# A streaming encoder layer on eight cores: the bfloat16 copy of x made by a ScalarE cast in place of a second load

### What is the reference?

```python
def in_proj(x, pos, w_in):
    p = jnp.einsum('btd,de->bte', x, w_in)
    rq, rk, rv, rg, sq, sk, sv = jnp.split(p, PROJ_OFFSETS, axis=-1)
    ...

def post_block(x, mix, w_out, ln1_w, ln1_b, w_up, w_down, ln2_w, ln2_b):
    x = layer_norm(ALPHA * x + jnp.einsum('btm,md->btd', mix, w_out), ln1_w, ln1_b)
    h = jnp.square(jax.nn.relu(jnp.einsum('btd,df->btf', x, w_up)))
    return layer_norm(ALPHA * x + jnp.einsum('btf,fd->btd', h, w_down), ln2_w, ln2_b)

    # prompt (8 streams x 2048 frames, 1024 wide); the sample frames go the same way
    rq, rk, rv, rg, sq, sk, sv = in_proj(xp, pos_p, w_in[l])
    o_ret, s_fin = retention_prompt(rq, rk, rv)
    mix = jnp.concatenate([retention_out(o_ret, rg, ret_gn_w[l]), swa_prompt(sq, sk, sv, swa_sinks[l])], axis=-1)
    xp_new = post_block(xp, mix, w_out[l], ...)
```

### What does the change do?

The second load is taken out for steps 3 to 16 (0 to 2 keep it). SyncE loads the float32 rows three steps ahead in place of two, with three semaphores in place of two. At the end of its step s ScalarE casts the rows of step s + 3 from `yacc` to `xb`, and the transpose of `xb` waits for that cast.

```diff
+        d_x = [sem("d_x%d" % i) for i in range(3)]
...
+        def n_xf(s):
+
+            return 16 * (s // 3 + 1) + (16 if s % 3 == 0 else 0)
...
+            def x_cast(s):
+                act.wait_ge(d_x[s % 3], n_xf(s))
+                act.wait_ge(d_xT[s % 2], 16 * (s // 2))
+                act.copy(xb[s % 2][:, :], yacc[:, s - 1, :]).then_inc(a_xb, 1)
+
...
                 if nxt:
                     gate_tanh(s + 1)
+                if s + 3 < NS:
+                    x_cast(s + 3)
                 if 3 <= s < 10:
                     x1_cast(X1_ORDER[s - 3])
...
             def residual(s):
...
-                dve.wait_ge(d_x[s % 2], n_x(s))
+                dve.wait_ge(d_x[s % 3], n_xf(s))
...
             for s in range(NS):
                 nxt = s + 1 < NS
-                if 1 <= s < NS - 2:
-                    load_xb(s + 2)
                 state_scale(s)
...
-                    sp.dma_start(out=yacc[:, t, :], in_=xp[t * 128:(t + 1) * 128, :]).then_inc(d_x[s % 2], 16)
+                    sp.dma_start(out=yacc[:, t, :], in_=xp[t * 128:(t + 1) * 128, :]).then_inc(d_x[s % 3], 16)
...
             def x_transpose(s):
                 R, i = rows_of(tile_of(s)), s % 2
-                sp.wait_ge(d_xb[i], n_x(s))
+                if s < 3:
+                    sp.wait_ge(d_xb[i], n_x(s))
+                else:
+                    sp.wait_ge(a_xb, s - 2)
...
             load_x(0)
             load_x(1)
+            load_x(2)
...
             for s in range(NS - 1):
+                if s + 3 < NS:
+                    load_x(s + 3)
                 if s + 2 < NS:
                     load_rtab(s + 2)
-                    load_x(s + 2)
                 if 1 <= s < NS - 2:
                     x_transpose(s + 2)
```

More of the change, by code:

```diff
@@ L309, in pair @@
             return [sem(name + "%d" % i) for i in range(2)]
-        d_rtab, d_xb, d_xT, d_x, d_qkT, d_sq, d_PT, d_mr, d_ms, d_st, d_rets = (pair(n) for n in (
-            "d_rtab", "d_xb", "d_xT", "d_x", "d_qkT", "d_sq", "d_PT", "d_mr", "d_ms", "d_st", "d_rets"))
+        d_x = [sem("d_x%d" % i) for i in range(3)]
+        d_rtab, d_xb, d_xT, d_qkT, d_sq, d_PT, d_mr, d_ms, d_st, d_rets = (pair(n) for n in (
+            "d_rtab", "d_xb", "d_xT", "d_qkT", "d_sq", "d_PT", "d_mr", "d_ms", "d_st", "d_rets"))
         d_os, d_ck, d_ckT, d_cv, d_kvs, d_kvp, d_retp, d_y = (sem(n) for n in (
@@ L325, in build_nc @@
             "p_proj", "p_sc", "p_o", "p_kv", "p_ss", "p_pv", "p_op", "p_up", "p_dn"))
-        (a_gcol, a_wo, a_sq, a_V, a_kvf, a_v, a_th, a_Sb, a_ex, a_sexp, a_lnn, a_x1bf, a_hr, a_n2) = (sem(n) for n in (
-            "a_gcol", "a_wo", "a_sq", "a_V", "a_kvf", "a_v", "a_th", "a_Sb", "a_ex", "a_sexp", "a_lnn", "a_x1bf",
+        (a_gcol, a_wo, a_sq, a_V, a_kvf, a_v, a_th, a_Sb, a_ex, a_sexp, a_lnn, a_xb, a_x1bf, a_hr, a_n2) = (sem(n) for n in (
+            "a_gcol", "a_wo", "a_sq", "a_V", "a_kvf", "a_v", "a_th", "a_Sb", "a_ex", "a_sexp", "a_lnn", "a_xb", "a_x1bf",
             "a_hr", "a_n2"))
```

### What does the profiler show before the change?

One profiled execution on the slowest core, in us unless ns is written; L12 is line 12 of the kernel. 1 busy time (PEld: TensorE's weight loads), 2 busy tenths in 40 slices (PEclk: granted clock), 3 DMA queues, 4 the chain that ended last, 5 costly groups with the idle time before them and its releaser, 6 DMA issues.

```text
span 917.1 us, 14271 instructions; the slowest of 8 cores (892.7 to 917.1 us)
## 1 busy us (share of the span) xinstructions
PE 755.9 (82%) x4272; PEld 368.4 (40%) x4272; DVE 403.4 (44%) x949; ACT 256.6 (28%) x578; POOL 438.3 (48%) x521
## 2 busy tenths in 40 slices
PE   1358688787988886739979999999999999988980
PEld 0123244343444443315434444544445544544430
DVE  0124487766878877303111122111221112477786
ACT  0122644434444444213221111211112121133312
POOL 6222377655767668533533423433234332255655
PEclk9678899999999999779998999999999999999996
DMA  9999776879687769671277505520054200021113
GB/s 114 161 214 198 151 125 118 127 116 162 125 136 132 143 109 96 91 115 41 47 70 114 92 1 69 69 46 1 1 69 69 46 1 1 1 76 69 46 46 138
DMA packets 151674, 81.37 MB, mean 89 GB/s; under 512 B 111856, under 2 KB 139536, under 8 KB 151600
## 3 DMA queue, kind: packets, MB, share of 16 engines
q1 hardware_dynamic: 120080, 49.33, 28.8%
q0 software_dynamic: 31520, 31.13, 23.9%
HBM read 71.44 MB, written 9.47 MB: 88 GB/s over the span
## 4 chain that ended last, share of the span: by engine, by line
PE 51%; DMA 16%; SPq 10%; issue 7%; POOL 7%; DVE 6%; ACT 2%; POOLq 0%; DVEq 0%; ACTq 0%
PE pb L588 23%; PE pb L570 21%; DMA swaT<-o_sb 4%; PE pb L384 3%; DMA PT<-P 3%; DMA xb<-xp 3%; DMA yacc<-ck 3%; SPq L1430 2%; PE pb L543 2%; DMA qkT<-qk_tm 2%; SPq L1400 2%; DMA skT<-sqk_tm 1%; DMA x1T<-x1bf 1%; SPq L1417 1%; POOL qk_tm L1112 1%
## 5 line engine op out<-in xcount | busy, mean ns | idle before, releaser
L1301 POOL TENSOR_TENSOR hT<-hr 128x384 bf16<-128x384 bf16 (+2 forms) x160 | 156.5, 984 | 261.5 <-ACT hr L752 251.0
L384 PE MATMUL pb<-WA,xT 128*128 128x512 bf16 (+3 forms) x816 | 191.3, 384 | 52.6 <-DMA WA<-w_in 23.0
L570 PE MATMUL pb<-x1T,WA 128*128 128x384 bf16 (+2 forms) x1120 | 208.4, 347 | 16.3 <-ACT hr L752 14.9
L752 ACT ACTIVATE hr<-pb 128x384 bf16<-128x384 f32 (+2 forms) x160 | 82.2, 517 | 357.7 <-PE pb L570 342.0
L1005 DVE TENSOR_TENSOR yacc<-yacc,pb 128x512 f32<-128x512 f32 (+1 forms) x102 | 69.3, 686 | 199.4 <-PE pb L588 199.4
L570 PEld LDWEIGHTS pb<-x1T,WA 128*128 128x128 bf16 x1120 | 110.7, 100 | 111.9 <-issue 27.8
L384 PEld LDWEIGHTS pb<-WA,xT 128*128 128x128 bf16 (+1 forms) x816 | 78.8, 103 | 140.9 <-issue 80.7
L588 PE MATMUL pb<-WB,hT 128*128 128x512 bf16 (+1 forms) x544 | 121.1, 383 | 3.5 <-DVE yacc L1005 3.5
L588 PE MATMUL pb<-WA,hT 128*128 128x512 bf16 (+1 forms) x544 | 119.3, 379 | 0.0
L588 PEld LDWEIGHTS pb<-WB,hT 128*128 128x128 bf16 (+1 forms) x544 | 53.3, 98 | 69.2 <-issue 7.7
L588 PEld LDWEIGHTS pb<-WA,hT 128*128 128x128 bf16 (+1 forms) x544 | 53.0, 98 | 64.0 <-issue 1.0
(11 more groups left out here) (126 smaller groups left out, 734.7 us busy)
## 6 DMA issues: line engine op xcount, KB each, us to landing
yacc<-xp SPq DMA_DIRECT2D x16, 512.0 KB, 5.4
y_p<-yacc SPq DMA_DIRECT2D x16, 512.0 KB, 2.6
WA<-w_up POOLq DMA_DIRECT2D x14, 512.0 KB, 8.0
WA<-w_in POOLq DMA_DIRECT2D x5, 1024.0 KB, 29.8
xb<-xp POOLq DMA_DIRECT2D x16, 256.0 KB, 5.3
WA<-w_down POOLq DMA_DIRECT2D x8, 512.0 KB, 7.8
WB<-w_down POOLq DMA_DIRECT2D x8, 512.0 KB, 6.0
yacc<-w_out POOLq DMA_DIRECT2D x1, 2048.0 KB, 40.9
```

Of the source, the lines that this page charges most:

```text
L384: ins = pe.matmul(PB[BANK[name]][0:R, 0:c1 - c0], lhsT=xT[s % 2][:, kc, 0:R], rhs=w_in_sb(name)[:, kc, :], start=(kc == 0), stop=(kc == 7))
L570: ins = pe.matmul(PB[up_bank(fc)][:, 0:ncol], lhsT=wup(bi, fc // 2)[:, kc, fc % 2 * 128:fc % 2 * 128 + 128], rhs=x1T[b][:, kc, :], start=( ...
L752: act.activation(hr[n % 2][:, 0:ncol], PB[up_bank(fc)][:, 0:ncol], AF.Relu).then_inc(a_hr, 1)
L1301: TT(hT[u % 2][:, fc, 0:ncol], hr[n % 2][:, 0:ncol], hr[n % 2][:, 0:ncol], op=ALU.mult).then_inc(g_hT, 1)
```

### How long did it take before?

| | before |
|---|---|
| median of 3 runs | 923.32 us (917.24 to 945.99) |
| profiled execution | 918.99 us, span of its slowest core 917.1 us |
| TensorE matmul busy | 755.9 us (82%) |
| VectorE, ScalarE, GpSimd busy | 403.4, 256.6, 438.3 us |
| hardware DMA queue, software DMA queue | 49.33 MB and 28.8%; 31.13 MB and 23.9% of 16 engines' span |
| HBM read, written | 71.44 MB, 9.47 MB |
| chain that ended last | PE 51%, DMA 16%, SyncE's issue 10%, GpSimd 7%, DVE 6%, ACT 2% |

### What was expected?

The prediction took SyncE's chain of transpose issues to bound the mixer steps. From 923.3 us it took 10 of 14.4 us of xb waits and 2 to 3 us for quieter DMA queues, 13 in all: 910 us, range 899 to 921.

### What happened to the run time?

Run time went down by 1.3%.

| | before | after |
|---|---|---|
| median of 20 runs | 922.73 us | 909.07 us |
| ratio, 95% interval | | 0.9872 [0.9853, 0.9891] |
| span of the slowest core | 917.1 us | 905.1 us |
| hardware queue, share of 16 engines' span | 28.8% | 26.8% |
| software queue, MB and share | 31.13 MB, 23.9% | 27.46 MB, 21.2% |

The kernel became 1.28% faster, about 11.8 us of 922.7. The medians in the table are of all 20 runs, and the ratio is of the fast ones alone, since some runs of either kernel fall into a slower state; so the medians lie a little further apart, 13.7 us. First, where: the views of the tile `xb` for both kernels. The number behind "to" is the start of the last x transpose.

The account below looks back on a forecast made before the run.

Parts of the forecast that it names:

- The place of the gain: Mixer steps, up to about 410 us of the span, on SyncE's chain of about 1.2 us issues; feed-forward units left alone.
- The wait: SyncE's x transpose no longer waits for the xb load: 14.4 us in 10 steps at most, 10 counted as gain.
- the rest: Part of the 14.4 us at xb not counted: SyncE arrives earlier at its wait for mix, already 26.4 us.
- The load: Mixer steps, 512 KB less read in each of 14: transposes land earlier on quieter DMA queues, 2 to 3 us gained.
- mostly off the chain: GpSimd in 14 mixer steps: about 0.64 us of issue saved in each, mostly not on the chain of waits.
- The cast: ScalarE at the step's end: about 1.04 us within 3.26 us of idle time, ending before mix, so the transpose never waits.
- The way to the slower side: x transpose queues behind the 512 KB x load; transposes land 2 us later in 14 steps, about 941 us; slower 0.07.

### Why was the prediction right, and which terms were not?

The gain of 1.28%, 11.8 us of 922.73, has two causes of about the same size: SyncE no longer waits for a load before its x transpose (5 to 8 us), and the load itself is no longer there (4 to 7 us). With the load put back into the changed kernel and nobody waiting for it, the ratio to the kernel before was 0.9946, against 0.9872 for the change itself; with the transpose waiting for it as well, it was 1.0001. By this pair 0.55% is the wait, and some 0.74% or 7 us is the load, the latter across two chips. With the same load issued a whole step ahead in the kernel before, so that only the wait went, the ratio was 0.9916, which leaves 4 us for the load.

The place of the gain: right. The prediction put it into the mixer steps and into SyncE's chain of issues of about 1.2 us each. The last x transpose came 10.8 us earlier in the median of the cores, the first feed-forward matmul 9.5 us, and SyncE's issue fell from 10% to 6% of the chain. The Trainium skill, "Perfetto Trace Analysis", section "DMA Instruction — HWDGE (DVE, Sync)", says that the row of such an instruction covers the sequencer's part and not the data's movement; the trace agrees, with P's transposes issued in 1.22 us and landing 4.31 us after the issue's start on the chain.

The wait: the mechanism right, the size too large. The prediction took 10 of SyncE's 14.4 us at xb as gain, and expected the rest to come back at SyncE's wait for mix. Taking the wait alone away, by issuing the same load a whole step earlier in the kernel before, gave 7.7 us; putting the wait alone back cost 5.2 us. So 5 to 8 us of the 14.4 were on the path. The rest did come back, but elsewhere: the wait for mix stayed as it was (12.8 us before and 13.3 after in the stretch from 60 to 340 us), and the wait for the attention outputs, which SyncE comes to behind the x transpose, grew from 2.2 to 8.3 us. Two small slips in the reading change nothing: the load landed at 208.11 us, and 208.23 is the start of the x transpose; and SyncE's work for the mix transpose, the x1 transpose and the two loads took 4.4 us there, not 5.

The load: the term that was mis-sized the other way. The prediction counted 2 to 3 us for quieter DMA queues; the runs showed 4 to 7 us for the load without its wait. That the bytes cost time shows on one chip: two loads in each of 14 steps that nobody waits for cost 23.5 us over the changed kernel, and 7.6 us when they carried a sixteenth of the bytes in as many packets. That GpSimd's issue of 0.64 us is "mostly off the chain", as the prediction had it, is neither shown nor refuted: some 2.4 of the 7.6 us lie in two steps in which GpSimd also waits for the memory that the added loads go to, while in an undisturbed step with two small loads it still stands idle for 3.71 us.

So it is luck that 910 us came out so near 909.07: one term was 2 to 5 us too large, the other 1 to 5 us too small, and the two errors cancelled in the sum.

How the bytes slow the step is shown only in part. The mix transpose, issued together with the load, landed in 5.5 us with it and in 3.1 us without. When the load was moved half a step earlier, onto the P and qk transposes, these landed in 5.4 and 5.7 us in place of 2.8 and 3.3, and the kernel was no faster than before (1.0037) although SyncE no longer waited for the load. With two whole loads that nobody waits for, SyncE's issue of the x transpose took 1.69 us in the median in place of 1.23, and the last 13 of these issues 21.5 us together in place of 16.1 (medians of the cores): SyncE, through whose issues the chain of waits runs, is held some 5 us longer. How much of that is part of the 23.5 us, and where the rest arises, no run shows. The Trainium skill, "DMA: Bandwidth & Descriptors", section "Issuing engines are not separate DMA queues", says that transfers issued by SyncE, ScalarE and GpSimd interleave on the same 16 engines; the trace agrees, 3.1 us against 5.1 us for the mix transpose with the load put back. The Trainium skill adds there that the issuing sequencer's time is usually small beside the transfer; here an issue took 0.64 us, and the load landed 4.7 to 4.9 us after it was issued.

The cast: right. It was forecast to fit into ScalarE's idle time. With the cast left out the ratio was 0.9886 [0.9826, 0.9946], with it 0.9872 and 0.9860, and in the trace it ends before mix begins.

The way to the slower side, in which the x transpose queues behind the x load issued just ahead: it did not come. The x transpose lands in 5.2 us, 5.1 before.

### What carries over to other kernels?

Where an engine that only issues transfers sits on the chain, look at what it waits for, and take its waits as an upper bound: here 5 to 8 us of 14.4 were gained, and 6 came back at its next wait. The second load of the same rows was paid twice here, once as a wait and once as a neighbour of the transfers on the chain. Issued a whole step earlier, it cost only the second; issued half a step earlier, beside P's transposes, it cost as much as before. Such a load can be priced by adding one or two that nobody waits for; look in the trace whether the added load brings a wait of its own, as it did here once.

### What did the runs show that was not expected?

A load of 256 KB in bfloat16 (512 KB read) by GpSimd's queue that nobody waits for slowed a kernel that moves only about 90 GB/s: 0.74% for one in each of 14 steps (against the changed kernel on another chip), 2.6% for two. Whether the price grows faster than the number of loads is open, since the run with two holds one wait of GpSimd more, and the two steps around it took 39.3 us against 34.4.
